# Conditioning products in four column groups, and exponentials one unit later, in a hybrid streaming layer

## What was changed

Eight products of a chunk are spread over four column groups: product k uses weights of 32 columns (two silu columns, the rest zero, from `silu_pad`) and writes its result to PSUM partitions 32(k mod 4) and up, so that each group accumulates two of the eight. VectorE copies the 128 x 128 tile of partial sums into `ada_part`. At the start of the next unit TensorE turns that tile and adds the four groups in one product with `row_pick` (a 128 x 2 matrix of ones at rows 32k and 32k+1), into PSUM columns that stay until the end. The eight transposes after the last unit go; VectorE adds the bias vector from PSUM in four operations. In branch B ScalarE takes the exponentials of unit n+2 instead of n+3.

```diff
@@ -293,7 +293,9 @@
         kBS_lo = at("kBS_lo", [P, 2, P], F32R, C + 4608)
         biasB = at("biasB", [P, 8, 2 * P], F32, C + SEL_W)
         ada_c = [at(f"ada_c{s}", [P, KT, P], F32, B + (2304, 12992)[s]) for s in range(2)]
-        ada_rows = at("ada_rows", [P, 8, P], F32, B + 14016)
+        silu_pad = at("silu_pad", [P, KT, 32], F32, z_out_at)
+        row_pick = at("row_pick", [P, 2], F32, z_out_at + 256)
+        ada_part = [at(f"ada_part{s}", [P, P], F32, z_out_at + 264 + P * s) for s in range(2)]
         biasBS = at("biasBS", [P, 4, 3 * CHUNK], F32, B)
         vwin = at("vwin", [P, P], F32, C + SEL_W + 2048)
         kwin_d = at("kwin_d", [P, 2, 2, HD], F32, W + 5568)
@@ -358,7 +360,7 @@
 
         def exp_ahead(n):
 
-            k = n + (2 if n < NA else 3)
+            k = n + 2
             return units[k] if k < (NA if n < NA else NU) else None
 
         def turned_after(n):
@@ -482,9 +484,9 @@
         IDX_TILES = [T_QI + 1, T_QI + 2, T_QI + 3, T_KV]
         NADA = 4 * DM // P
 
-        def ada_out_at(j):
-
-            return bank(6 + (NA + j) % 2, 512, slice(0, 2))[:, 2 * P:3 * P]
+        def ada_out_at(j, rows=slice(0, P)):
+
+            return bank(6 + (NA + j) % 2, 512, rows)[:, 2 * P:3 * P]
 
         def q_spans(g, odd):
 
@@ -1218,10 +1220,20 @@
             def ada_chunk(j):
 
                 pe.wait_ge(sem(f"ada_c_in{j % 2}"), 16 * (j // 2 + 1))
+                if j == 0:
+                    pe.wait_ge(sem("silu_padded"), 1)
+                if j >= 2:
+                    pe.wait_ge(sem("ada_copied"), j - 1)
                 for k in range(KT):
-                    ins = pe.matmul(ada_out_at(j), siluT[:, k::KT], ada_c[j % 2][:, k, :],
-                                    start=(k == 0), stop=(k == KT - 1))
+                    ins = pe.matmul(ada_out_at(j, slice(32 * (k % 4), 32 * (k % 4) + 32)), silu_pad[:, k, :],
+                                    ada_c[j % 2][:, k, :], start=(k < 4), stop=(k >= 4))
                 ins.then_inc(sem("ada_used"), 1)
+
+            def turn_ada(j):
+
+                pe.wait_ge(sem("ada_copied"), j + 1)
+                pe.matmul(bank(6 + (NA + j + 1) % 2)[:, 3 * P + 2 * j:3 * P + 2 * j + 2], ada_part[j % 2][:, :], row_pick[:, :],
+                          start=True, stop=True).then_inc(sem("ada_turned"), 1)
 
             def weigh_all(u):
 
@@ -1254,9 +1266,12 @@
             logits(units[2])
             for u in units:
                 n = u["n"]
-                if 0 <= n - 1 - NA < NADA:
+                if 0 <= n - 1 - NA <= NADA:
                     pe.wait_ge(sem("y_done"), n - 2)
-                    ada_chunk(n - 1 - NA)
+                    if n - 1 - NA:
+                        turn_ada(n - 2 - NA)
+                    if n - 1 - NA < NADA:
+                        ada_chunk(n - 1 - NA)
                 pe.wait_ge(sem("probs_made"), n + 1)
                 for g, _, tiles in u["groups"][:2]:
                     turn_probs(u, g, tiles)
@@ -1287,9 +1302,6 @@
             weigh_all(units[NU - 1])
             for part in range(3):
                 turn_outputs(7, part)
-            for m in range(8):
-                ins = pe.transpose(bank(6, 1024)[:, m * P:m * P + P], ada_rows[:, m, :], ident[:, :])
-            ins.then_inc(sem("ada_turned"), 1)
 
 
             for g, _ in units[NU - 1]["turn"]:
@@ -1606,7 +1618,6 @@
                     keys_hi(kBS_hi[:, :, :].rearrange("p g k -> p (g k)"), bank(0, 2 * P), "kwin_turned", 1, "kB_hi_done")
                     probs(units[n + 1])
                     probs(units[n + 2])
-                    probs(units[n + 3])
             for part in range(3):
                 turn_hi(7, part)
 
@@ -1988,7 +1999,9 @@
                 dv.wait_ge(sem(f"probT_used{g % 2}"), before + 1)
                 j = n - NA
                 if 0 <= j < NADA:
-                    dv.tensor_copy(ada_rows[32 * (j % 4):32 * (j % 4) + 2, j // 4, :], ada_out_at(j))
+                    if j >= 2:
+                        dv.wait_ge(sem("ada_turned"), j - 1)
+                    dv.tensor_copy(ada_part[j % 2][:, :], ada_out_at(j)).then_inc(sem("ada_copied"), 1)
                 if u["blk"] is None:
                     for half in range(2):
                         r = slice(64 * half, 64 * half + 64)
@@ -2032,7 +2045,14 @@
                     keys_lo(kB_lo[:, :, :], kB_raw[:, :, :], kB_hi[:, :, :], "kB_hi_done", 1, "kB_lo_done")
                     keys_lo(kBS_lo[:, :, :].rearrange("p g k -> p (g k)"), bank(0, 2 * P),
                             kBS_hi[:, :, :].rearrange("p g k -> p (g k)"), "kB_hi_done", 2, "kB_lo_done")
-                    link(dv.memset(ada_rows[:, :, :], 0.0))
+                    link(dv.memset(silu_pad[:, :, :], 0.0))
+                    for s in range(2):
+                        ins = dv.tensor_copy(silu_pad[:, :, s:s + 1], siluT[:, KT * s:KT * s + KT].unsqueeze(2))
+                    link(ins)
+                    link(dv.tensor_tensor(row_pick[:, :], ident[:, 0:2], ident[:, 32:34], ALU.add))
+                    link(dv.tensor_tensor(row_pick[:, :], row_pick[:, :], ident[:, 64:66], ALU.add))
+                    link(dv.tensor_tensor(row_pick[:, :], row_pick[:, :], ident[:, 96:98], ALU.add))
+                    dv.sem_inc(sem("silu_padded"), 1)
                     dv.wait_ge(sem("biasB_in"), 16)
                     link(dv.memset(biasB[64:P, :, 3 * CHUNK:4 * CHUNK], NEG))
                     link(dv.memset(biasB[0:64, :, 0:CHUNK], NEG))
@@ -2042,8 +2062,13 @@
             normalised(units[NU - 1])
             for part in range(3):
                 turn_lo(7, part)
-            dv.wait_ge(sem("ada_turned"), 1)
-            mod_out(16, NADA, [bank(6, 1024)[:, s::32] for s in range(2)])
+            dv.wait_ge(sem("ada_turned"), NADA)
+            for s in range(2):
+                for odd in range(2):
+                    ins = dv.tensor_tensor(modT[:, 16 + odd:16 + NADA:2, s],
+                                           bank(6 + (NA + odd + 1) % 2)[:, 3 * P + 2 * odd + s:3 * P + 2 * NADA:4],
+                                           vecT[:, 16 + odd:16 + NADA:2], ALU.add)
+            link(ins)
             gain(gain2, 4, 56)
             dv.sem_inc(sem("mod_done"), 1)
```

## The computation

```python
def trunk_layer(x, c, mixer, w_ada, b_ada, g_norm1, w_in, w_oa, w_ob, w_out, g_norm2, w_up, w_down):
    mod = jnp.einsum('bd,de->be', jax.nn.silu(c), w_ada) + b_ada        # 1024 -> 6 * 1024, for two c
    sh1, sc1, gt1, sh2, sc2, gt2 = jnp.split(mod[:, None, :], 6, axis=-1)
    h = rms_norm(x, g_norm1) * (1.0 + sc1) + sh1
    q_a, k_a, v_a, q_idx, k_idx, w_idx, q_b, k_b, v_b, gate_a, gate_b = project_in(h, w_in)
    y_a, y_b, state = mixer(q_a, k_a, v_a, q_idx, k_idx, w_idx, q_b, k_b, v_b)
    merged = (jax.nn.sigmoid(gate_a) * jnp.einsum('bte,ed->btd', y_a, w_oa)
              + jax.nn.sigmoid(gate_b) * jnp.einsum('bte,ed->btd', y_b, w_ob))
    x = x + gt1 * jnp.einsum('btd,de->bte', merged, w_out)
    h2 = rms_norm(x, g_norm2) * (1.0 + sc2) + sh2
    u = jax.nn.relu(jnp.einsum('btd,df->btf', h2, w_up))
    x = x + gt2 * jnp.einsum('btf,fd->btd', u * u, w_down)
    return x, state

# branch B, per head: 64 queries against 192 keys
    m = jnp.maximum(jnp.max(logits, axis=-1, keepdims=True), sink)
    p = jnp.exp(logits - m)
    denom = jnp.sum(p, axis=-1, keepdims=True) + jnp.exp(sink - m)
    p = (p / denom).astype(v.dtype)
```

## The kernel as it stood

| what | value |
|---|---|
| median of three runs | 1854.78 us (1854.12 to 1858.07) |
| the profiled execution's own time | 1850.08 us |
| its span in the profile | 1848.3 us |
| TensorE busy | 1777.5 us, 96% |
| VectorE busy | 944.8 us, 51% |
| ScalarE busy | 645.1 us, 35% |
| GpSimd busy | 588.8 us, 32% |
| chain that ended last, TensorE's share | 82% |
| branch B with its 32 chunks, first to last product of a chunk | 711.6 to 837.0 us |

### Profiler output for the unedited kernel

How to read it: one execution, slowest core, us unless ns; L and a number is a source line. 1 busy time by engine, 2 the same in 40 slices (tenths; PEclk the granted TensorE clock), 3 DMA queues, 4 the chain that set the end, 5 groups by cost and what they waited for, 6 DMA issues and landing times.

```text
span 1848.3 us, 30124 instructions
## 1 busy us (share of the span) xinstructions
PE 1777.5 (96%) x11062; PEld 1688.2 (91%) x11062; DVE 944.8 (51%) x2290; ACT 645.1 (35%) x1253; POOL 588.8 (32%) x335
## 2 busy tenths in 40 slices
PE   7899999999989998999999999999999999999996
PEld 2688999999979887779999999999999999999996
DVE  1657888899156765555655532323333232323234
ACT  4445566641255555453312240304040303121212
POOL 1421222224776651112322222323222333223330
PEclk9899999999999998999999999999999999999998
DMA  9230224242442235653341111111111111111102
GB/s 337 86 69 25 65 93 110 89 132 82 127 124 73 72 77 145 169 150 121 123 167 56 35 46 46 46 46 36 43 45 45 45 39 40 45 45 45 45 34 97
DMA packets 179321, 153.47 MB, mean 83 GB/s; under 512 B 20240, under 2 KB 162016, under 8 KB 178688
## 3 DMA queue, kind: packets, MB, share of 16 engines
q1 hardware_dynamic: 165968, 132.85, 24.8%
q10 hardware_dynamic: 13280, 19.64, 2.9%
HBM read 127.34 MB, written 25.19 MB: 83 GB/s over the span
## 4 chain that ended last, share of the span: by engine, by line
PE 82%; DVE 5%; DMA 4%; ACT 3%; SPq 2%; POOL 2%; issue 1%; DVEq 0%; POOLq 0%; ACTq 0%
PE psum L889 66%; PE psum L1195 3%; PE psum L1222 2%; PE psum L1186 2%; PE psum L1085 2%; PE psum L1045 2%; PE psum L984 1%; DMA q_raw<-zT_scratch 1%; POOL q_hl L805 1%; DMA ada_w<-in_w_ada 1%; DMA w_raw<-in_w_out 1%; DMA ada_c<-in_w_ada 1%; DVE u_lo L2123 1%; PE psum L930 1%; PE psum L1164 1%
## 5 line engine op out<-in xcount | busy, mean ns | idle before, releaser
L889 PE MATMUL psum<-h_hi,w_hi 128*128 128x362 f32 (+2 forms) x1392 | 458.2, 329 | 2.5 <-DVE h_lo L2101 1.6
L889 PE MATMUL psum<-h_lo,w_hi 128*128 128x362 f32 (+2 forms) x1392 | 457.9, 329 | 0.0
L889 PE MATMUL psum<-h_hi,w_lo 128*128 128x362 f32 (+2 forms) x1392 | 457.4, 329 | 0.0
L761 POOL CAST w_hi<-w_raw 128x1024 fp32r<-128x1024 f32 x112 | 125.7, 1123 | 1009.4 <-PEq L893 863.4
L763 POOL TENSOR_TENSOR w_lo<-w_raw,w_hi 128x1024 fp32r<-128x1024 f32 x112 | 281.5, 2514 | 9.0
L2085 DVE SCALAR_TENSOR_TENSOR xT<-psum,modT,xT 128x364 f32<-128x364 f32 (+3 forms) x288 | 136.2, 497 | 267.1 <-PE psum L889 267.1
L889 PEld LDWEIGHTS psum<-h_hi,w_hi 128*128 128x128 f32 x1392 | 261.7, 188 | 3.2 <-DVE h_lo L2101 1.9
L889 PEld LDWEIGHTS psum<-h_lo,w_hi 128*128 128x128 f32 x1392 | 262.0, 188 | 0.0
L889 PEld LDWEIGHTS psum<-h_hi,w_lo 128*128 128x128 f32 x1392 | 261.9, 188 | 0.0
L1647 ACT ACTIVATE u_relu<-u_relu,b_up 128x364 f32<-128x364 f32 (+3 forms) x128 | 63.4, 519 | 553.4 <-DVE u_relu L2135 553.4
L889 PE MATMUL psum<-u_hi,w_hi 128*128 128x362 f32 (+1 forms) x768 | 253.4, 330 | 3.2 <-DVE u_lo L2123 3.2
(11 more groups left out here) (295 smaller groups left out, 2967.6 us busy)
## 6 DMA issues: line engine op xcount, KB each, us to landing
w_raw<-in_w_in SPq DMA_DIRECT2D x32, 512.0 KB, 4.1
ada_c<-in_w_ada SPq DMA_DIRECT2D x32, 512.0 KB, 4.2
w_raw<-in_w_up SPq DMA_DIRECT2D x32, 512.0 KB, 4.1
w_raw<-in_w_down SPq DMA_DIRECT2D x32, 512.0 KB, 3.4
zT_scratch<-z_out ACTq DMA_DIRECT2D x27, 544.0 KB, 2.7
q_raw<-zT_scratch SPq DMA_DIRECT2D x32, 272.0 KB, 5.2
gate<-zT_scratch SPq DMA_DIRECT2D x16, 544.0 KB, 4.5
ada_w<-in_w_ada SPq DMA_DIRECT2D x4, 2048.0 KB, 12.8
```

Of the source, the lines that this page charges most:

```text
L761: pl.tensor_copy(w_hi[slot][:, :], w_raw[slot][:, :]).then_inc(sem("w_hi_made"), 1)
L889: ins = pe.matmul(bank(b, n), w[:, k, wc], x[:, a, c0:c0 + n], start=(m == 0 and p == 0), stop=(m == len(wk) - 1 and p == 2))
```

## A guess before measuring

TensorE was taken to set the pace in branch B: -0.44 us per unit, -14 us over 32, +5 and +2 us given back, -1.02 us for the final transposes; sum -8 us, so 1847 us, range 1836 to 1862.

## On the chip

The kernel now needs 0.71% more time.

| | before | changed |
|---|---|---|
| median | 1854.54 us (7 runs, 1846.62 to 1858.07) | 1864.84 us (7 runs, 1857.40 to 1880.53) |
| ratio to the kernel before | | 1.0071, 95% interval 1.0047 to 1.0095 |
| span of the profiled execution | 1848.3 us | 1855.6 us |
| mean granted clock of TensorE in it | 0.987 | 0.974 |

The profiled execution of the changed kernel is the fastest of its seven runs (1857.40 us).

The account below looks back on a forecast made before the run.

Parts of the forecast that it names:

- the list of what is given back: Branch B losses set against the gain: VectorE hanging beside GpSimd, +5 us, and late weight chunks, about +2 us.
- the way to the other side: Column groups run one after the other: each of 32 units pays 0.7 us more, time 1883 us; slower: 0.18.
- The column groups: Conditioning products of one chunk in branch B: running nearly side by side, 0.7 us instead of 1.84 us.
- The wait: Start of the next unit: TensorE stands about 0.5 us in every unit for VectorE's copy of the partial sums.
- The turning product: Added TensorE product in each unit, about two instructions with full weights: 0.2 us.
- late weight chunks: A weight chunk behind other loads took 5.58 us to land; at a shorter period about +2 us shows.
- a tiny operation beside a GpSimd one: In three units VectorE hangs 2.15 us on it; TensorE then waits about 1.6 us longer, +5 us.
- The exponentials: Taking them ahead by two lifts a ScalarE wait that is mostly off the path: nothing counted.

## Review

### Why the prediction was wrong

The prediction was 1847 us, a gain of 8 us; the changed kernel took 1864.84 us against 1854.54 us, a loss of 10 us. The main cause is TensorE's clock. In the 155 us around branch B, the windowed attention beside which the conditioning products run, its mean granted clock was 0.78 instead of 0.97, so it ran 68 us at the lower level (1.2 GHz) where it had been 9 us. The short products are what let the clock stay down.

The other terms came out close to their forecast in sum. At the full clock the 32 chunks (a chunk is the eight products that make 128 outputs) gain 32 x (1.84 - 0.57) = 41 us, 4 us more than predicted; the new wait for VectorE's copy costs 20 us, 4 us more than predicted; the new turning product costs 32 x 0.35 = 11 us, 5 us more than predicted. What is left is a gain, and the clock turned it into a loss.

**Which step failed.** The sum took every duration at the pace of the kernel before, and treated shorter work on TensorE as time saved. That TensorE's pace depends on the work it is given was left out, in the sum, in the list of what is given back, and in the way to the other side, which was column groups running in turn (1883 us).

**What the clock cost.** In the changed kernel's trace a unit, from the first product of one chunk to that of the next, took 3.66 us in the mean of the 17 that lie wholly at the upper level and 5.44 us in the mean of the seven wholly at the lower. So 59 more us at the lower level (68 - 9) do the work of about 59 x 3.66 / 5.44 = 40 us, a loss of some 19 us. The runs of the changed kernel give a second size: the fastest took 1857.40 us at a mean clock of 0.974, the slowest 1880.53 us at 0.961, which is 2 x 0.026 x 1855.6 = 96 us against 2 x 0.039 x 1878.7 = 147 us at the lower level, 23 us of time for 50 us of it, or 0.46 per us; by that 59 us cost 27 us. The Trainium skill (TensorE: Matmul & The Clock Gate, section Terms) puts the penalty at the time spent throttled times one minus the clock's ratio, half of it at this level; the runs agree, with 0.46. The profile is of the fastest run: without those 19 to 27 us its 1857.40 us would have been 1830 to 1838 us, an estimate, better than predicted.

**What shows that it was the clock.** With three idle products (identity times identity, the result read by nobody) put where TensorE stood, the kernel took 1849.81 us, 15 us less than without them, and the clock in the stage was 0.93; its two runs with the highest clock, 0.988 and 0.989 over the whole execution, took 1839 us. With the eight products in one column group, wait and turning product left in, the clock was 0.95 although TensorE stood for the copy no less (23.0 us against 20.4). With the four groups and that wait removed, it was still only 0.82; with one group and the wait removed, 0.96. So the time at the lower level goes with the shortened products, not with the wait for the copy. This overturned the first theory, which had blamed the wait. It does not hang on single profiles: over the whole execution every run of the three kernels with four groups and no idle products had a clock of 0.960 to 0.979, and every run recorded with its clock of the kernels with long products, the kernel before among them, 0.983 to 0.990.

**When the clock fell.** In every kernel's branch B six GpSimd instructions of 2.49 us each split the queries. In the five traces where the clock fell past the start of branch B, it fell 13 times, each time 3 to 5 us after the start of one of these six, where TensorE had just stood for them or for a VectorE operation that they held up. The kernel before, which has the same six instructions, had no such fall. So the stands look like the occasion, and the short products like the reason that the clock stayed low for 20, 7 and 31 us in the changed kernel instead of 3 us. No run left these GpSimd instructions out or moved them, so their part is not shown.

**The column groups: right, even better.** The prediction gave 0.7 us for the products of a chunk; they took 0.57 us at the upper level, 1.84 / 0.57 = 3.2 times as fast as before. The groups do run side by side. The Trainium skill (TensorE: Matmul & The Clock Gate, section Measured speedup vs the span model) has 2.38 for three column groups and wider products; this trace shows the same kind of gain. Put back into one group, with all else changed, the kernel took 1880.95 us, which the 1883 us of the stated way to the other side foretold, in part by luck: the wait (23 us) and the turning product (11 us) were dearer than the 16 and 6 us in that sum.

**The wait: right in kind, a little small.** The prediction put 0.5 us in each unit for TensorE standing behind the copy of the partial sums; it was 0.66 us in the mean. With the turning product moved behind the logits the wait was gone, 0.2 us in all, and the kernel took 1834.96 us, ratio 0.9909 (0.9887 to 0.9932) to the kernel before. So the change held a gain that its order of instructions gave away: that one move is worth 30 us in the changed kernel, and 24 us where the products stay in one group.

**The turning product: too small.** Predicted 0.2 us, it held the chain for 0.35 us at the upper level and 0.56 us at the lower.

**Given back elsewhere.** Predicted were 2 us for late weight chunks; the trace shows one wait of 1.1 us for a chunk. Predicted were 5 us because VectorE hangs on a tiny operation beside a GpSimd one, three times for 2.15 us. It hung six times in branch B, for 1.5 to 2.15 us; the stands right behind three of these, 1.22, 1.28 and 1.66 us, are together some 2 us longer than three usual ones of 0.66 us. As a term of the sum this was too large; what the prediction did not see is that the clock fell behind such stands.

**The exponentials.** Nothing was counted for them. Alone they gave a ratio of 0.9975 (0.9956 to 0.9995), about 4 us of gain; with them undone in the changed kernel it took 1868.61 us, no different from 1864.84. They are not the cause of the loss.

**What stays open.** Whether the wait, on top of its 20 us, also cost some clock: removing it saved 30 us with short products and 24 us with long ones, a difference as large as the intervals. No kernel was run that held the clock without adding or lengthening TensorE work, so the cost of the clock is worked out from stretches at both levels and from the spread of the runs.

### What to carry to other kernels

Before counting a shortened product as saved time, read the granted clock of the stage in the profile after: if the same group of instructions shows two durations (0.57 and 1.01 us here), part of the gain is paid back in clock. When a result of TensorE has to pass through another engine and back, place the instruction that uses it behind independent work: here one move behind the logits turned a kernel 0.7% slower into one 0.9% faster. The move paid with long products as well (24 us).

### What the runs showed of the hardware that was not expected

Three idle products in each of 32 units made a kernel 15 us faster, with the granted clock in the stage at 0.93 instead of 0.78. Past the start of branch B the clock fell only behind stands of TensorE that hang on the same few GpSimd instructions; with long products, where it fell at all, it was back up after 3 us. The clock also differs from run to run of one kernel, and the time with it: seven runs of the changed kernel had 0.961 to 0.974 over the whole execution and took 1880.53 to 1857.40 us. With the exponentials three ahead and the four column groups it was 0.67 in the stage of the profiled execution, the lowest of all.
